# One group of attention work per projection tile in a two-layer hybrid encoder step

## The diff under test

Only `SCHEDULE` differs. For tiles 15 to 25 everything that PE does for the heads now stands ahead of the tile, with the tile's eight blocks behind it in one piece; before, a second group stood behind the fourth block. `att_o` n now follows `att_t` n+1 instead of `att_s` n+2 and half a tile. The value and key transposes `tok`, and the retention steps `ret_o` and `ret_mu`, move into the same group, some of them a tile later. `squares a` moves from the middle of tile 25 to the head of tile 26. Tile 26 keeps two groups, with `stat a` ahead of `att_o` 9 in the second.

```diff
-    + [("att_s", 0)] + P8[15][:1] + [("tok", 0), ("tok", 4)] + P8[15][1:]
-    + [("att_s", 1), ("att_a", 0), ("ret_s", 1)] + P8[16]
-    + [("att_t", 0), ("att_s", 2), ("att_a", 1), ("ret_state",)] + P8[17][:1] + [("att_o", 0), ("ret_o", 0)] + P8[17][1:]
-    + [("att_t", 1), ("att_s", 3), ("att_a", 2), ("ret_o", 1)] + P8[18][:1] + [("att_o", 1), ("ret_mu", 0)] + P8[18][1:]
-    + [("att_t", 2), ("att_s", 4), ("att_a", 3), ("ret_mu", 1)] + P8[19][:1] + [("att_o", 2), ("tok", 1)] + P8[19][1:]
-    + [("att_t", 3), ("att_s", 5), ("att_a", 4), ("tok", 5)] + P8[20][:1] + [("att_o", 3)] + P8[20][1:]
-    + [("att_t", 4), ("att_s", 6), ("att_a", 5)] + P8[21][:1] + [("att_o", 4), ("tok", 2)] + P8[21][1:]
...
-    + [("att_t", 8), ("att_s", 10), ("att_a", 9)] + P8[25][:1] + [("att_o", 8), ("squares", "a")] + P8[25][1:]
-    + [("att_t", 9), ("att_s", 11), ("att_a", 10)] + P8[26][:1] + [("att_o", 9), ("stat", "a")] + P8[26][1:]
+    + [("tok", 0), ("tok", 4), ("att_s", 0)] + P8[15]
+    + [("ret_s", 1), ("att_s", 1), ("att_a", 0)] + P8[16]
+    + [("att_t", 0), ("ret_state",), ("att_s", 2), ("att_a", 1)] + P8[17]
+    + [("att_t", 1), ("att_o", 0), ("ret_o", 0), ("att_s", 3), ("att_a", 2)] + P8[18]
+    + [("att_t", 2), ("att_o", 1), ("tok", 1), ("ret_o", 1), ("att_s", 4), ("att_a", 3)] + P8[19]
+    + [("att_t", 3), ("att_o", 2), ("ret_mu", 0), ("tok", 5), ("att_s", 5), ("att_a", 4)] + P8[20]
+    + [("att_t", 4), ("att_o", 3), ("ret_mu", 1), ("tok", 2), ("att_s", 6), ("att_a", 5)] + P8[21]
...
+    + [("att_t", 8), ("att_o", 7), ("att_s", 10), ("att_a", 9)] + P8[25]
+    + [("att_t", 9), ("att_o", 8), ("squares", "a"), ("att_s", 11), ("att_a", 10)] + P8[26][:1] + [("stat", "a"), ("att_o", 9)] + P8[26][1:]
```

More of the change, by code:

```diff
@@ L91 @@
-    + [("att_t", 2), ("att_s", 4), ("att_a", 3), ("ret_mu", 1)] + P8[19][:1] + [("att_o", 2), ("tok", 1)] + P8[19][1:]
-    + [("att_t", 3), ("att_s", 5), ("att_a", 4), ("tok", 5)] + P8[20][:1] + [("att_o", 3)] + P8[20][1:]
-    + [("att_t", 4), ("att_s", 6), ("att_a", 5)] + P8[21][:1] + [("att_o", 4), ("tok", 2)] + P8[21][1:]
-    + [("att_t", 5), ("att_s", 7), ("att_a", 6)] + P8[22][:1] + [("att_o", 5), ("tok", 6)] + P8[22][1:]
-    + [("att_t", 6), ("att_s", 8), ("att_a", 7)] + P8[23][:1] + [("att_o", 6), ("tok", 3)] + P8[23][1:]
@@ L96 @@
-    + [("att_t", 7), ("att_s", 9), ("att_a", 8)] + P8[24][:1] + [("att_o", 7), ("tok", 7)] + P8[24][1:]
-    + [("att_t", 8), ("att_s", 10), ("att_a", 9)] + P8[25][:1] + [("att_o", 8), ("squares", "a")] + P8[25][1:]
-    + [("att_t", 9), ("att_s", 11), ("att_a", 10)] + P8[26][:1] + [("att_o", 9), ("stat", "a")] + P8[26][1:]
+    + [("tok", 0), ("tok", 4), ("att_s", 0)] + P8[15]
+    + [("ret_s", 1), ("att_s", 1), ("att_a", 0)] + P8[16]
+    + [("att_t", 0), ("ret_state",), ("att_s", 2), ("att_a", 1)] + P8[17]
@@ new lines @@
+    + [("att_t", 1), ("att_o", 0), ("ret_o", 0), ("att_s", 3), ("att_a", 2)] + P8[18]
+    + [("att_t", 2), ("att_o", 1), ("tok", 1), ("ret_o", 1), ("att_s", 4), ("att_a", 3)] + P8[19]
+    + [("att_t", 3), ("att_o", 2), ("ret_mu", 0), ("tok", 5), ("att_s", 5), ("att_a", 4)] + P8[20]
+    + [("att_t", 4), ("att_o", 3), ("ret_mu", 1), ("tok", 2), ("att_s", 6), ("att_a", 5)] + P8[21]
+    + [("att_t", 5), ("att_o", 4), ("tok", 6), ("att_s", 7), ("att_a", 6)] + P8[22]
+    + [("att_t", 6), ("att_o", 5), ("tok", 3), ("att_s", 8), ("att_a", 7)] + P8[23]
@@ L99 @@
+    + [("att_t", 7), ("att_o", 6), ("tok", 7), ("att_s", 9), ("att_a", 8)] + P8[24]
+    + [("att_t", 8), ("att_o", 7), ("att_s", 10), ("att_a", 9)] + P8[25]
+    + [("att_t", 9), ("att_o", 8), ("squares", "a"), ("att_s", 11), ("att_a", 10)] + P8[26][:1] + [("stat", "a"), ("att_o", 9)] + P8[26][1:]
     + [("att_t", 10), ("att_a", 11), ("spread", 2), ("spread", 3), ("att_o", 10), ("att_t", 11), ("spread", 4), ("lo", 2), ("out", 0),
```

## The computation

```python
z = h @ P['w_in'][l]                       # 3344 columns, split into the heads' inputs
# gated linear attention: o_a, state          (4 heads)
# differential attention, per query block and head:
s = q k^T ; s = where(visible, s - slope * dist, -1e30)
p = softmax(s, axis=-1)                    # two maps per head
a = p[0] - lam * p[1]
o = a @ v
# retention: scores * decay, o_r, state, then layer norm of o_r
o_r = _layer_norm(o_r, ret_norm) * silu(rg)
o_d = _rms_norm(o_d, diff_subln) * (1 - lam_init)
out = concatenate([o_a, o_d, o_r]) @ P['w_out'][l]
```

## The kernel as it stood

| What | Value |
|---|---|
| Time, median of 3 | 1412.16 us (1411.04 to 1413.54) |
| The profiled execution | 1408.09 us, span 1406.3 us |
| PE busy | 1362.9 us, 97% of the span |
| DVE busy | 807.3 us, 57% |
| ACT busy | 625.0 us, 44% |
| Mean granted TensorE clock | 0.992 |
| One projection matmul, mean of L617 and L618 | 309 ns |

### One profiled run, no edit

One profiled execution on the slowest core, in us unless ns is written; L12 is line 12 of the kernel. 1 busy time (PEld: TensorE's weight loads), 2 busy tenths in 40 slices (PEclk: granted clock), 3 DMA queues, 4 the chain that ended last, 5 costly groups with the idle time before them and its releaser, 6 DMA issues.

```text
span 1406.3 us, 24734 instructions
## 1 busy us (share of the span) xinstructions
PE 1362.9 (97%) x9649; PEld 1326.6 (94%) x9649; DVE 807.3 (57%) x1224; ACT 625.0 (44%) x987; POOL 130.4 (9%) x129
## 2 busy tenths in 40 slices
PE   6999999989999999999999999999899999999998
PEld 6999999978899999999999999999788999999998
DVE  4655544687655665564366555347865467555542
ACT  4444444552344554443454444346324455444333
POOL 2000000360000200000020000013500011000000
PEclk9999999999999999999999999999999999999999
DMA  5755555442233355545545554564322344555552
GB/s 154 204 165 164 161 159 155 139 108 77 79 113 102 103 155 149 149 142 149 153 116 149 148 150 147 148 175 112 86 78 84 98 120 123 149 149 149 149 145 72
DMA packets 351770, 187.34 MB, mean 133 GB/s; under 512 B 6316, under 2 KB 348600, under 8 KB 351704
## 3 DMA queue, kind: packets, MB, share of 16 engines
q1 hardware_dynamic: 348368, 177.49, 44.8%
q0 software_dynamic: 2496, 7.93, 1.6%
q10 hardware_dynamic: 840, 0.99, 0.3%
HBM read 182.07 MB, written 4.33 MB: 133 GB/s over the span
## 4 chain that ended last, share of the span: by engine, by line
PE 86%; DVE 6%; DMA 3%; ACT 2%; issue 1%; DVEq 1%; POOL 1%; ACTq 0%; SPq 0%; POOLq 0%
PE ps L616 26%; PE ps L617 26%; PE ps L618 26%; DVE w_l L495 2%; DVE scores L1423 1%; PE ps L905 1%; DMA raw<-in_w_in_dram 1%; PE ps L915 1%; DMA raw<-in_ffn_w_up_dram 1%; PE ps L804 1%; PE ps L926 1%; PE ps L672 1%; PE ps L679 1%; PE ps L879 1%; DMA raw<-in_w_out_dram 0%
## 5 line engine op out<-in xcount | busy, mean ns | idle before, releaser
L616 PE MATMUL ps<-xn_l,w_h 128*128 128x320 f32 x1840 | 579.9, 315 | 3.0 <-DVE xn_l L1260 2.0
L618 PE MATMUL ps<-xn_h,w_h 128*128 128x320 f32 x1840 | 569.2, 309 | 0.0
L617 PE MATMUL ps<-xn_h,w_l 128*128 128x320 f32 x1840 | 569.0, 309 | 0.0
L495 DVE TENSOR_TENSOR w_l<-raw,w_h 128x1024 fp32r<-128x1024 f32 (+1 forms) x340 | 408.3, 1203 | 181.9 <-ACT w_h L486 181.8
L486 ACT ACTIVATE w_h<-raw 128x1024 fp32r<-128x1024 f32 (+1 forms) x342 | 353.2, 1035 | 262.8 <-DMA raw<-in_ffn_w_down_dram 130.0
L616 PEld LDWEIGHTS ps<-xn_l,w_h 128*128 128x128 f32 x1840 | 346.4, 188 | 12.8 <-issue 3.6
L617 PEld LDWEIGHTS ps<-xn_h,w_l 128*128 128x128 f32 x1840 | 346.6, 188 | 0.7
L618 PEld LDWEIGHTS ps<-xn_h,w_h 128*128 128x128 f32 x1840 | 346.4, 188 | 0.0
L616 PE MATMUL ps<-hid_l,w_h 128*128 128x320 f32 x704 | 217.4, 309 | 0.0
L617 PE MATMUL ps<-hid_h,w_l 128*128 128x320 f32 x704 | 217.3, 309 | 0.0
L618 PE MATMUL ps<-hid_h,w_h 128*128 128x320 f32 x704 | 217.3, 309 | 0.0
(11 more groups left out here) (226 smaller groups left out, 1182.6 us busy)
## 6 DMA issues: line engine op xcount, KB each, us to landing
raw<-in_ffn_w_up_dram SPq DMA_DIRECT2D x176, 512.0 KB, 3.9
raw<-in_ffn_w_down_dram SPq DMA_DIRECT2D x64, 448.0 KB, 3.8
raw<-in_w_in_dram SPq DMA_DIRECT2D x54, 512.0 KB, 3.8
raw<-in_ffn_w_down_dram SPq DMA_DIRECT2D x32, 512.0 KB, 4.0
raw<-in_w_out_dram SPq DMA_DIRECT2D x16, 512.0 KB, 4.0
const<-in_tables_dram POOLq DMA_DIRECT2D x8, 272.0 KB, 4.4
x_in<-in_x_prompt_dram SPq DMA_DIRECT2D x1, 1024.0 KB, 3.8
scores<-in_cache_diff_k_dram POOLq DMA_DIRECT2D x2, 512.0 KB, 5.1
```

The costliest lines, as they stand in the source:

```text
L495: dve.tensor_tensor(w_l[s][:, 0:cols], raw[s][:, 0:cols], w_h[s][:, 0:cols], ALU.subtract).then_inc(w_lo, 1)
L616: pe.matmul(out, w_h[s][:, w], xl, start=first, stop=False)
L617: pe.matmul(out, w_l[s][:, w], xh, start=False, stop=False)
L618: return pe.matmul(out, w_h[s][:, w], xh, start=False, stop=last)
```

## Expected

PE was taken as the bound, busy 97% of the span. Gains of 1.9 us against losses of 3.8 us a layer gave 3.8 us more for two layers, so 1416.0 us, range 1411.5 to 1419.0.

## On the chip

About level: a run takes 0.47% more time than it did.

The changed kernel takes 1416.97 us (median of 20 runs, 1408.97 to 1420.59), the kernel before 1410.02 us in the same comparison (20 runs). The ratio is 1.0047, with an interval of 1.0033 to 1.0062: slower by 6.6 us at 1410 us (the medians differ by 7.0 us).

What follows compares the result with a forecast made beforehand.

Steps and rivals of the forecast that it cites:

- the sum: Whole kernel: losses of 3.8 us less gains of 1.9 us a layer, so 3.8 us more for two layers.
- it reads the bank late: Heads of tiles 21 and 20: tok 2 waits 1.4 us and tok 5 about 0.6 us for DVE to read bank 3.
- In tile 19 ret_o 1 waits about 1.0 us for ACT: Tile 19: ret_o 1 waits about 1.0 us for ACT's copy of tok 1, which now waits for att_o 1.
- The wait for the states goes: ret_o 0 comes a tile later, so its 0.5 us wait for the states goes.
- the wait between tok 0 and tok 4 loses 0.4 us: tok 4's 1.2 us wait for the copy of tok 0 stays, perhaps 0.4 us shorter with ACT free of exponentials.
- The first head statistics (stat a, in tile 26) wait 0.8 us for the squares: Tile 26: stat a needs squares that start only after att_o 8, costing about 0.8 us.
- The clock may shift by a microsecond or two either way: Near the statistics, where the granted clock dips may shift the time by a microsecond or two either way.
- the group term: Ten tiles per layer lose their second group, saving 0.1 us per return to projection, 1.0 us a layer.
- The rival: Group changes cost PE 0.25 us more, ten times a layer, bank waits are half: about 1407 us; chance of faster 0.12.

Runs made afterwards that it cites:

- the waits alone: The kernel before with only the three pairs of bank 3 neighbours put at the heads of tiles 19, 20 and 21; 1418.10 us, ratio 1.0045.

## Review

### Why the time came out near the prediction, and which of its steps missed

The change made the kernel slower, 1410.0 to 1417.0 us (ratio 1.0047, 1.0033 to 1.0062), where 1416.0 us, or 3.8 us more than before, had been predicted. Put against the kernel before of the same comparison, the growth is 7.0 us in the medians (6.6 by the ratio), nearly double. That the time itself was met within 1 us is in part luck: the sum started from a median of three runs, 1412.2 us, where 20 runs give 1410.0.

**The main cause is a wait for one PSUM bank.** Bank 3 is shared by the transposes of keys and values (`tok`) and the retention steps (`ret_o`, `ret_mu`), and the change put three pairs of them next to each other at the heads of tiles 19 to 21, with no projection work between them. PE then waits until another engine has emptied the bank: 0.8 us (ACT), 0.67 us and 1.40 us (DVE) in the trace after, 2.87 us a layer, 5.7 us for both. With only the order inside these three groups changed, so that the transpose comes first and the retention step last, the waits fell to 0.2 us a layer and the kernel took 1409.4 us, as before the change (ratio 0.9995, 0.9979 to 1.0011). With only the three pairs put into the kernel before, it took 1418.1 us against 1411.3 us (1.0045, 1.0028 to 1.0062).

Point by point:

- *At the head of a tile DVE first evicts the tile and makes a low part, so it reads the bank late: 1.4 us in tile 21, 0.6 us in tile 20.* Right in tile 21, 1.40 us: DVE's low part ran from 382.20 to 383.41 us while PE had been ready since 382.73. In tile 20 the size is right, 0.67 us, and the reason is not: DVE had ended its low part at 375.72 us and sat idle for 0.37 us until PE had finished ret_mu 0. PE there waits for nothing but the read itself, 0.49 us, and the handing over.
- *In tile 19 ret_o 1 waits about 1.0 us for ACT, whose copy of the transposes now stands behind att_o 1.* The wait came, 0.8 us. ACT did make the copy of the transposes first, but what held that copy was the high part of a weight tile on ACT, until 367.42 us; att_o 1 was done by about 367.2.
- *The wait for the states goes, 0.5 us, and the wait between tok 0 and tok 4 loses 0.4 us.* Right: 0.5 us gone, and 1.2 us became 0.7.
- *Not seen: another wait of the kernel before that goes too.* att_o 3, in the middle of tile 20, waited 0.8 us for the copy of tok 5, which stood behind an exponential on ACT. The row stands among the waits of the kernel before.
- *Each return from a group to the projection costs 0.1 us, so one group less in ten tiles gives 1.0 us a layer.* Wrong: it gives nothing. The return does take 0.1 us longer (0.40 to 0.42 us for that matmul against 0.31). But with one group per tile, without the new waits and with tiles 25 and 26 as before, the kernel gained 3.1 us in the part of the span worked out at full clock, and the waits that are gone account for 3.2. The term is about zero (-0.1 us, ± 0.4, for nine groups in each of two layers). The trace shows why: where the group ends in transposes, these take 0.24 us from their start to the projection, against 0.33 us when other attention work follows, so what the first projection matmul takes longer, 0.09 us from start to start, the step ahead of it takes less. The price had been read from one row, without the row ahead of it.
- *The first head statistics (stat a, in tile 26) wait 0.8 us for the squares.* The wait is 0.3 to 0.4 us in the changed kernel. The new order of tiles 25 and 26 as a whole costs more than that: alone in the kernel before it added 2.7 us (± 0.4) for two layers to the full-clock part, and putting it back in the changed kernel took 1.8 us off. The stop for the squares costs PE 0.5 us from start to start in the first layer of the changed kernel (0.65 us from the last projection matmul to the first product, against 0.15), and 1.3 us in the two layers with the new order alone. Another 0.2 us a layer in the changed kernel is a wait for a product of DVE in the spread of the statistics. The rest isn't placed.
- *The clock may shift by a microsecond or two either way.* It was 3.1 us (± 1.0), all one way: the mean of span times (1 - granted clock) is 16.3 us over 20 runs after and 13.2 us over 30 runs before. In the profiled executions the stretch at half clock behind the statistics lasts about 10 us in both layers after, against some 7 and 3 us before, but about half of the time at half clock in the changed kernel's execution lies elsewhere, outside the changed tiles. Why is open. The new order of tiles 25 and 26 alone did not raise this share (13.0 us), the waits alone hardly (14.8 against 13.9 us), and the changed kernel, which has both, did (16.3 us; 16.0 with the narrow products of the statistics dealt out between projection blocks).

The full-clock part rose by 3.9 us (to about 1 us, as the two sets of runs of the kernel before differ by 0.9), close to the predicted sum of 3.8. All waits of PE in the two mixers add up to 11.1 us in the trace after and 7.4 in the one before, 3.7 us more. That the sum was met is partly luck: the group term gave 2 us too much gain for two layers, the missed wait of att_o 3 gave 1.6 us too little, and the new order of tiles 25 and 26 cost about 2 us where 1.6 had been booked. The rest of the 7 us, 3.1 us, is the clock's share.

The rival, that a change of group costs PE much more than the one matmul shows and the kernel gets faster, is answered: one group per tile by itself is worth nothing measurable. What can be gained here, with the transposes first and tiles 25 and 26 as before, is 5.8 us (1405.6 against 1411.3 us). It came from waits that go and from a clock's share that was 2.4 us (± 1.1) lower.

### What to carry to other kernels

Before steps are moved next to each other, list for each shared buffer who empties it and what that engine has to do first at that place in its own order. Of two neighbours on one bank, put first the one whose reader is idle there, and last the one whose reader is busy: this alone was worth 7.6 us here (1417.0 to 1409.4), 5.0 of it in the full-clock part, where the waits are, and 2.5 (± 1.4) in the clock's share. Take the price of a switch from start to start over the step ahead of it too, and not from one longer row. And place every row of the waits before predicting, also those that the change seems not to touch.

### What the runs showed of the hardware that had not been expected

The granted clock of one kernel differs from run to run by more than the change moves: in 20 runs of the changed kernel it went from 0.985 to 0.995, with times from 1420.6 to 1409.0 us, while span times clock stayed at 1398.3 us with a standard error of 0.3. In windows of 2 us inside the stretch behind the statistics it is 0.50, before and after it 1.00, the two levels of 1.2 and 2.4 GHz; windows at its edges lie between. PE was busy all through the stretch, and ahead of the fall it had been at the 21 products of one or two columns, its only work from 415.05 us on. In the kernel before no wait stands ahead of these products, which start at 411.63 us, and the clock falls all the same, at about 415 us. The further stretches came behind times when PE was partly idle (0.83 for 250 to 260 us, with PE busy for 1.53 of the 2 us from 254). The Trainium skill, "TensorE: Matmul & The Clock Gate", section "What's actually happening", says that the gate's setting follows how busy PE has been lately, and that one kernel started with 6, 11 or 14 slow matmuls in different runs; the spread of the 20 runs agrees in kind, and the rows show besides that PE can count as busy in the profile and still lose the clock. Dealing the narrow products out between projection blocks did not change the clock's share (16.0 us against 16.3, ± 1.0).

A switch from steps that use 128 rows of the array to scores that use 64 costs time inside a group: the three transposes took from 367.65 to 368.07 us, 0.42 us, ahead of scores in the kernel before, and from 366.41 to 366.74, 0.33 us, ahead of att_o in the changed kernel. In the changed kernel the same switch stands further on in the group, ahead of the scores, so merging two groups does not take it away. The Trainium skill, "TensorEngine Tiling (Array Packing)", section "Key Properties", says that a change of tiling mode drains TensorE; the 0.09 us here agree. Ahead of a projection matmul three transposes took 0.24 us (383.85 to 384.09), and that matmul then 0.24 instead of 0.15, so by this sum the return cost nothing.
